# One fixed order for a hybrid layer: the mixer split by tokens between chunks 1 and 2, its second part placed between the expert gathers of tiles 0 and 1

## The chip, the cores and the metric

The kernel runs on one core of a Trainium2 chip, as one program with five engines that work side by side: TensorE (PE, matmul; PEld are its weight loads), VectorE (DVE), ScalarE (ACT), GpSimd (POOL) and SyncE (SP). Each engine has its own instruction stream, runs it strictly in order, and waits on semaphores for the others. The metric is the device time of one execution in microseconds (us), lower is better.

## What is computed

One decoder layer over a prompt of 1024 tokens, and one step for 8 sample tokens. Model width is 1024 and all data are float32. The reference, cut to what matters:

```python
h = rmsnorm(x); proj = h @ w_in
# 4 heads, chunk after chunk of tokens: each chunk needs the state that the one before left
o_a, s_gla = gla(q_a, k_a, v_a, log_a, s_gla)           # gated linear attention
qk, conv   = causal_conv([bq, bk], conv)                # width 4, then silu
o_b, c, n  = mlstm(q_b, k_b, bv, gates, c, n, m)
x = x + (sigmoid(gate_a) * o_a + sigmoid(gate_b) * o_b) @ w_out
# PEER: 8 heads, each picks 16 of 16384 experts for each token
q = rmsnorm(x) @ wq; s = q . subkeys                    # two sides of 128 keys
eidx, g = top16 of the 16 x 16 sums of the best 16 keys of each side, softmax
a = gelu(x_n . peer_u[eidx])                            # 128 rows of 1024 for each token
x = x + sum(g * a * peer_v[eidx])                       # 128 rows of 1024 for each token
y = rmsnorm(x)
```

The outputs are y for both groups and the final states of the mixer.

## The kernel before

Tokens are cut into 8 chunks (in the PEER part: tiles) of 128; the 8 sample tokens are tile 8. There are three parts, one behind the other, with a barrier of all engines at the end of the first and of the second.

**norm1_and_gates** normalises x and stores h, transposed, in DRAM.

**mixer** loops over the 4 heads. A head begins with the sample tokens and the projection of chunk 0, and then takes 8 steps, one for each chunk. In step n TensorE transposes what it projected before (`t1`), projects chunk n+1 in five groups of columns (g = 0 to 4, 512 columns wide, the last 256), and between these multiplies for the attention of chunk n: `s2` (scores and the product with the old state), `s3` (numerator and new state), `s4` (transposes of the mixed result). Its order is t1, p0, p1, s2, p2, s3, p3, p4, s4. VectorE prepares decays, convolves, takes reciprocals and norms; ScalarE copies out of PSUM and takes exponentials. The result of a chunk goes to `mixT_d` in DRAM. The input weights of the next head (2 MB a group, 1 MB for the last) are loaded while the last chunk of a head is worked on, w_out (4 MB) after the last head.

**peer** follows one list, `peer_schedule()`, that every engine walks in the same order, each taking the items that are its own: `out` (mix times w_out), `norm2`, `hT`, and for each of 8 search heads `q`, `qT`, `sc`, `best`, `sums`, `pick`; then `softmax` and `idxT`. This is the search of a tile. An item `u` is one gather of 128 rows of peer_u (0.5 MB, issued by GpSimd, one row for each token) and its dot product with h on VectorE. An item `v` is one gather of 128 rows of peer_v for one token, which TensorE multiplies with a column of weights out of `Z`, as a 128x32 product for each half of the width, into one of four 32-column groups of `acc`. There are four buffers for U rows (RU) and six for V rows (RV). GpSimd issues gathers in list order and waits only until the buffer of a gather is free. Period i of the list holds V of tile i, U of tile i+1 and the search of tile i+2; at its end stand `gelu`, `weigh`, `wT`, `squares`, `final`, `fill` and `start`. Only the V product is quoted:

```python
elif what == "v":
    turn, s, j = v_turn[n, k], k // NSUB, k % NSUB
    ...
    pe.wait_ge(v_loaded[turn % RV], 16 * (turn // RV) + 16)
    for half in range(2):
        last = nc.tensor.matmul(acc[half][j * SUB:(j + 1) * SUB, :], ...)
    last.then_inc(v_used, 1)
```

## Time and profile before

| | before |
|---|---|
| time, median of 3 runs | 4928.02 us (4924.79 to 4939.13) |
| the profiled execution | 4917.18 us, its span 4915.5 us |
| TensorE busy | 3810.6 us (78%) |
| VectorE busy | 2952.9 us (60%) |
| ScalarE busy | 437.3 us (9%) |
| GpSimd busy | 2278.9 us (46%) |
| moved | 1213 MB, 1124 MB of it by GpSimd's queue |

The page's 40 slices are 123 us each. A digit is the busy share of a slice in tenths, DMA is the mean busy share of the 16 DMA engines. Rows of a timeline give the start, the duration, the engine, the line of the kernel, the operation, the written and the read names, and the count of instructions; a bracket gives the idle time ahead and what ended it. A float32 matmul shows as two instructions. The names with `a_`, `b_` and `c_` belong to the three parts.

### The profile page before, as it was taken

To read this page: it belongs to the slowest core of one execution; us is meant where nothing else is said; L and a number is where in the kernel's file an instruction comes from. 1 tells how busy PE (TensorE), PEld (TensorE's weight loads), DVE (VectorE), ACT (ScalarE), POOL (GpSimd) and SP (SyncE) were. 2 spreads that over 40 slices of the span, in tenths; PEclk is the share of its full clock that TensorE was granted. 3 is DMA by queue.
4 is the path that set the end of the run, shared out by engine and by line. 5 is a ranking of instruction groups with operands and counts; after the bars stand their busy time and mean duration, and the time that the engine had idled before them with its cause. 6 is when DMAs were issued, how large, how long until landed. Compare 5 with 4: busy or idle time off the path is not lost.

```text
span 4915.5 us, 38276 instructions
## 1 busy us (share of the span) xinstructions
PE 3810.6 (78%) x11459; PEld 1541.3 (31%) x11459; DVE 2952.9 (60%) x7681; ACT 437.3 (9%) x1045; POOL 2278.9 (46%) x2121
## 2 busy tenths in 40 slices
PE   5699899899999853157777777767777777777789
PEld 3355355355445432112222222222222222211122
DVE  4466656646656658866666666656666656666620
ACT  2112112112212200000000000000000000000000
POOL 0000000000000014567767767767767767777765
PEclk7799999999989976589999999999989999999999
DMA  4210410410410146789999999999999999999999
GB/s 149 56 44 19 125 38 25 124 37 20 129 37 19 44 173 205 244 299 372 383 350 380 386 340 380 379 340 384 378 347 386 374 344 374 375 365 376 377 351 344
DMA packets 387569, 1213.27 MB, mean 247 GB/s; under 512 B 60792, under 2 KB 101296, under 8 KB 386392
## 3 DMA queue, kind: packets, MB, share of 16 engines
q0 software_dynamic: 308112, 1124.21, 61.2%
q1 hardware_dynamic: 79304, 87.29, 5.7%
q8 instruction: 64, 1.05, 0.1%
q14 instruction: 89, 0.73, 0.0%
HBM read 1181.66 MB, written 29.14 MB: 246 GB/s over the span
## 4 chain that ended last, share of the span: by engine, by line
POOL 23%; DMA 17%; PE 12%; issue 8%; DVE 6%; ACT 0%; SPq 0%; DVEq 0%; ACTq 0%; POOLq 0%
DMA weights<-in_peer_v,c_idxT 13%; POOL weights L1588 12%; POOL c_ub L1588 11%; PE c_acc L1710 7%; DMA c_ub<-in_peer_u,c_idx 3%; PE c_po L1636 2%; DVE c_ub L1902 2%; PE c_pq L1659 1%; DMA weights<-mixT_d 1%; PE c_acc L1700 1%; DVE c_hot L1855 0%; DVE c_hot L1851 0%; DVE c_es L1857 0%; DVE c_yt L1879 0%; PE c_po L1719 0%
## 5 line engine op out<-in xcount | busy, mean ns | idle before, releaser
L1710 PE MATMUL c_acc<-weights,c_Z 128*32 128x512 f32 x4096 | 1721.0, 602 | 532.8 <-DMA weights<-in_peer_v,c_idxT 530.5
L1902 DVE CUSTOM_DVE_ANT_0 c_ub<-c_ub,c_h 128x1024 f32<-128x1024 f32 x1024 | 1242.6, 1224 | 936.0 <-DMA c_ub<-in_peer_u,c_idx 930.5
L1588 POOL DMA_INDIRECT weights<-in_peer_v,c_idxT x1024 | 1148.8, 1122 | 413.1 <-issue 213.6
L1588 POOL DMA_INDIRECT c_ub<-in_peer_u,c_idx x1024 | 1068.6, 1044 | 509.1 <-issue 295.7
L821 PE MATMUL b_pj<-weights,b_hcB 128*128 128x512 f32 (+1 forms) x2560 | 1025.4, 558 | 1.1 <-ACT b_s_v L1049 1.1
L1710 PEld LDWEIGHTS c_acc<-weights,c_Z 128*32 128x32 f32 x4096 | 346.4, 109 | 1777.8 <-DMA weights<-in_peer_v,c_idxT 1136.7
L821 PEld LDWEIGHTS b_pj<-weights,b_hcB 128*128 128x128 f32 x2560 | 488.5, 192 | 489.1 <-issue 474.4
L482 POOL DMA_DIRECT2D weights<-in_w_in x40 | 36.0, 911 | 1113.9 <-PE b_pj L821 1091.8
L1659 PE MATMUL c_pq<-c_wq,weights 128*128 128x256 f32 (+1 forms) x1152 | 276.8, 395 | 2.3 <-ACT weights L1735 2.3
L1659 PEld LDWEIGHTS c_pq<-c_wq,weights 128*128 128x128 f32 (+1 forms) x1152 | 209.0, 186 | 81.4 <-issue 41.8
L1742 ACT ACTIVATE c_qs<-c_pq 128x256 f32<-128x256 f32 (+1 forms) x72 | 27.5, 382 | 1981.0 <-PE c_pq L1659 1981.0
L887 PE MATMUL b_pj<-weights,hTs 128*8 128x512 f32 (+1 forms) x320 | 141.7, 607 | 46.8 <-DVE b_s_gateA L1233 35.6
L1675 PE MATMUL c_psc<-c_subT,c_qT 128*128 128x128 f32 (+1 forms) x288 | 55.3, 320 | 151.6 <-DVE c_rest L1819 150.7
L1636 PE MATMUL c_po<-weights 128*128 128x512 f32 x256 | 128.6, 662 | 55.4 <-DMA weights<-mixT_d 55.4
L673 POOL DMA_DIRECT2D weights<-in_w_out x1 | 0.9, 882 | 362.7 <-PE b_pj L821 362.7
L1094 DVE TENSOR_SCALAR b_gtmp<-b_eA 128x256 f32<-128x256 f32 x32 | 9.4, 294 | 212.9 <-ACT b_eA L979 212.9
L1153 DVE SCALAR_TENSOR_TENSOR b_y<-b_cbuf,b_taps,b_y 128x128 f32<-128x128 f32 x384 | 109.4, 347 | 12.6 <-ACT b_y L999 10.3
L1161 DVE RECIPROCAL b_ey<-b_ey 128x512 f32<-128x512 f32 x32 | 107.3, 3353 | 1.1
L1675 PEld LDWEIGHTS c_psc<-c_subT,c_qT 128*128 128x128 f32 (+1 forms) x288 | 40.4, 199 | 196.1 <-issue 192.7
L1636 PEld LDWEIGHTS c_po<-weights 128*128 128x128 f32 x256 | 53.4, 214 | 130.8 <-issue 87.3
L1902 DVE DVE_READ_ACCUMULATOR2_ANT c_a<- 128x1 f32 x1024 | 83.5, 82 | 0.0
L1648 PE MATMUL c_po<-ident,c_h 128*128 128x128 f32 (+1 forms) x144 | 29.0, 381 | 69.6 <-DVE c_h L1804 69.6
(340 smaller groups left out, 3085.0 us busy)
## 6 DMA issues: line engine op xcount, KB each, us to landing
weights<-in_w_in POOLq DMA_DIRECT2D x32, 1024.0 KB, 8.1
b_hcB<-hT_d SPq DMA_DIRECT2D x32, 512.0 KB, 3.6
c_ub<-in_peer_u,c_idx POOLq DMA_INDIRECT x1024, 6.1
weights<-in_peer_v,c_idxT POOLq DMA_INDIRECT x1024, 6.2
b_s_C<-in_state_mlstm_c SPq DMA_DIRECT2D x8, 1024.0 KB, 12.7
out_s_c<-b_s_C SPq DMA_DIRECT2D x8, 1024.0 KB
c_wq<-in_peer_wq SPq DMA_DIRECT2D x4, 2048.0 KB, 18.7
a_x<-in_x_prompt SPq DMA_DIRECT2D x8, 512.0 KB, 4.5
```

Of the source, the lines that this page charges most:

```text
L482: pool.dma_start(group_weights(res, g)[:, :, at:at + width], io["w_in"].rearrange("(k p) n -> p k n", p=P)[:, :, bass.ds(first + h * width ...
L821: last = nc.tensor.matmul(pj[g % 2][:, 0:WIDTH[g]], hc[:, b, k, :], w[g][:, k, :], start=(k == 0), stop=(k == KT - 1))
L887: last = nc.tensor.matmul(pj[g % 2][0:NS, 0:WIDTH[g]], res["hTs"][:, k, :], w[g][:, k, :], start=(k == 0), stop=(k == KT - 1))
L1153: last = nc.vector.scalar_tensor_tensor(out=y[:, t, :], in0=cbuf[:, b, t, j:j + P], scalar=taps[:, t // 2, t % 2, j:j + 1], in1=y[:, t, :] ...
L1161: chain(nc.vector.reciprocal(ey[:], ey[:]))
L1588: nc.gpsimd.indirect_dma_start(out=out, out_offset=None, in_=io[table], in_offset=bass.IndirectOffsetOnAxis(ap=at, axis=0)).then_inc(loade ...
L1636: last = nc.tensor.matmul(po[0:rows, k, :], src, wout[:, kt, k * 512:(k + 1) * 512], start=(kt == 0), stop=(kt == KT - 1))
L1659: last = nc.tensor.matmul(pq[0:rows, 0:2 * DK], hT[:, kt, 0:rows], wq[:, kt, k * 2 * DK:(k + 1) * 2 * DK], start=(kt == 0), stop=(kt == KT ...
L1675: last = nc.tensor.matmul(psc[k % 2][0:rows, c * NK:(c + 1) * NK], qT[:, c, 0:rows], subT[:, c, :], start=True, stop=True)
L1700: last = nc.tensor.matmul(to, ident[0:rows, 0:rows], x2[0:rows, b, half * 512:(half + 1) * 512], start=True, stop=False)
L1710: last = nc.tensor.matmul(acc[half][j * SUB:(j + 1) * SUB, :], Z[:, lo:lo + SUB], vb[:, turn % RV, half * 512:(half + 1) * 512], start=Fal ...
L1902: nc.vector.tensor_tensor_reduce(ub[:, turn % RU, :], ub[:, turn % RU, :], h2[:, b, :], 1.0, 0.0, ALU.mult, ALU.add, a[:, b, k:k + 1]).the ...
```

## The change

- The mixer's loop now takes only chunks 0 and 1 of each head (C0 = 2), and the sample tokens, in the order of before. It stores the states S and C and the last three columns ahead of the convolution in DRAM. While it ends, GpSimd's queue loads w_out and 5/8 of peer_wq.
- The 24 steps that remain (chunks 2 to 7 of four heads) are items of the PEER list: `merged_schedule()` deals out the search of tile 1, all mixer items and the search of tile 2, in this order, evenly over the first 248 of the slots that hold U of tile 0, and then V of tile 0 with U of tile 1. One slot is one U row, or one V and one U row. There is only one order for all engines.
- The step's order on TensorE is t1, p0, p1, p2, s2, p3, s3, p4, s4.
- All mixer loads of this part, the input weights for all four heads too, are issued by SyncE. Mixer and search share one arena (`extra`) and the weight area, so that the mixer's loads wait for the end of tile 1's search, and at `search_in` for tile 2 w_out and all of peer_wq are loaded again.
- x + mix and its norm are stored in DRAM (`x2_out`) and loaded again (`h2_in`, `xr_in`), for each tile 4 transfers of 0.5 MB more than before.
- V rows are multiplied in pairs: at an odd k, half 0 of rows k-1 and k, then half 1 of both. RV is 5, not 6. Z holds 64 rows and is filled in quarters.
- From tile 3 on the search items are dealt out over 118 slots, `out` in four parts.

```diff
+C0 = 2
...
-                with pe.Fori(0, CHUNKS // 2 - 1) as j:
-                    step(h, 2 * j, 0, turn + j, turn + j, first_head=h)
-                    step(h, 2 * j + 1, 1, turn + j, turn + j + 1)
-                step(h, CHUNKS - 2, 0, turn + 3, turn + 3)
-                step(h, CHUNKS - 1, 1, turn + 3, None, next_head=next_head)
+                step(h, C0 - 2, 0, turn + C0 // 2 - 1, turn + C0 // 2 - 1, first_head=h)
+                step(h, C0 - 1, 1, turn + C0 // 2 - 1, None, next_head=next_head)
...
-RV = 6
+RV = 5
...
+def mixer_items():
+    order = [("mixer_in", 0, 0)] + [("chunk_in", x, 0) for x in range(2)] + [("gain_in", 0, 0)]
+    order += [("w_in", 0, g) for g in range(NG)] + [("gates_in", x, 0) for x in range(2)] + [("state_in", 0, 0)]
...
+        order += [("pre", m, 0), ("t1", m, 0)]
...
+        order += [("powers", m, 0)] + project(0) + [("conv", m, 0), ("kq", m, 0), ("tap", m, 0)] + ahead(("ev", x, 0))
+        order += project(1) + [("y", m, j) for j in range(1, CONV)] + [("ey", m, 0)] + ahead(("ev", x, 1))
+        order += project(2) + [("qk", m, 0), ("s2", m, 0)] + ahead(("ev", x, 2))
+        order += project(3) + [("s2e", m, 0), ("att", m, 0)] + ahead(("gate", x, 2))
+        order += [("s3", m, 0), ("num", m, 0), ("squares2", m, 0), ("cst", m, 0)] + project(4)
+        order += [("mix", m, 0)] + ahead(("ev", x, 3)) + [("s4", m, 0)] + ahead(("ev", x, 4))
+        order += [("mT", m, 0), ("mix_out", m, 0)]
...
+def merged_schedule():
...
+    for n in range(1, C0):
+        first += prepare_items(n)
+    first += mixer_items() + prepare_items(C0)
...
+    until = C0 * SLOTS - 8
+    at = 0
+    for s, slot in enumerate(slots):
+        period = s // SLOTS - 1
+        if s < until:
+            share = len(first) * (s + 1) // until
+            order += first[at:share]
+            at = share
...
+        order += slot
+    return order
...
+            def search_in(n):
+                if n:
+                    sp.wait_ge(mT_done, STEPS)
+                    sp.wait_ge(mix_stored, 16 * STEPS)
+                    sp.wait_ge(state_stored, 48 * HEADS)
+                    sp.wait_ge(conv_stored, 32 * HEADS)
+                    sp.dma_start(wout, io["w_out"].rearrange("(k p) n -> p k n", p=P)).then_inc(wout_again, 16)
...
                 elif what == "v":
...
-                    for half in range(2):
-                        last = nc.tensor.matmul(acc[half][j * SUB:(j + 1) * SUB, :], Z[:, lo:lo + SUB],
-                                                vb[:, turn % RV, half * 512:(half + 1) * 512],
-                                                start=False, stop=(s == SUB - 1), tile_position=(0, j * SUB))
-                    last.then_inc(v_used, 1)
+                    if k % 2 == 0:
+                        continue
...
+                    for half in range(2):
+                        for o in (k - 1, k):
+                            turn, s, j, at = v_turn[n, o], o // NSUB, o % NSUB, o % ZT
+                            if half == 0:
+                                pe.wait_ge(v_loaded[turn % RV], 16 * (turn // RV) + 16)
+                            lo = at * SUB + SUB - 1 - s
+                            last = nc.tensor.matmul(acc[half][j * SUB:(j + 1) * SUB, :], Z[:, lo:lo + SUB],
+                                                    vb[:, turn % RV, half * 512:(half + 1) * 512],
+                                                    start=False, stop=(s == SUB - 1), tile_position=(0, j * SUB))
+                            if half == 1:
+                                last.then_inc(v_used, 1)
```

TensorE, from s3 of a step to the first projection of the next, before (L865 to L870 are s3, L821 the projections, L877 is s4, L834 and L836 are t1):

```order
84 L866 MATMUL b_pgla<-b_S,b_q 128x256
85 L867 MATMUL b_pgla<-b_qkv,b_attT 128x256
86 L868 MATMUL b_trA<-b_qkv,b_klast 128x256
87 L869 MATMUL b_pint<-b_v,b_kw 128x257
88 L870 MATMUL b_trB<-b_v,b_kw 128x257
89 L821 MATMUL b_pj<-weights,b_hcB 128x512 x8
90 L821 MATMUL b_pj<-weights,b_hcB 128x256 x8
91 L877 MATMUL b_p<-ident,b_mix 128x128 x2
```

Two groups of columns, 512 and 256 wide, stand between s3 and s4. The same place in the changed kernel, a step of the list among V rows (L2049 to L2057 are s3, L2015 the projections, L2063 is s4, L2025 and L2027 are t1, L2077 is a pair of V rows; c_extra is the arena):

```order
565 L2053 MATMUL c_pY<-c_extra 128x256
566 L2054 MATMUL c_pY<-c_extra 128x256
567 L2055 MATMUL c_pY<-c_extra 128x256
568 L2057 MATMUL c_pZ<-c_extra 128x256 x2
569 L2015 MATMUL c_pj<-weights,c_extra 128x256 x8
570 L2063 MATMUL c_pW<-ident,c_extra 128x128 x2
571 L2077 MATMUL c_acc<-c_vb,c_Z 32x512 x4
572 L2025 MATMUL c_pW<-ident,c_extra 128x128 x4
573 L2027 MATMUL c_pY<-ident,c_extra 128x128 x2
574 L2015 MATMUL c_pj<-weights,c_extra 128x512 x4
575 L2077 MATMUL c_acc<-c_vb,c_Z 32x512 x4
```

The group of 512 columns that stood between s3 and s4 is now ahead of s3; only the one of 256 is left there, and in some steps a pair of V rows.

VectorE in the changed kernel, behind s3 of a step (L2378 to L2382 are `num`, L2387 and L2389 `cst`, L2395 begins `mix`, L2441 is a U row and the read of its sum):

```order
1146 L2378 TENSOR_TENSOR c_extra<-c_pW,c_extra 128x257
1147 L2379 SCALAR_TENSOR_TENSOR c_extra<-c_extra 128x1
1148 L2381 TENSOR_TENSOR c_extra<-c_extra,gates 128x1
1149 L2382 RECIPROCAL c_extra<-c_extra 128x1
1150 L2387 SCALAR_TENSOR_TENSOR c_extra<-c_extra,c_pZ 128x256 x2
1151 L2389 SCALAR_TENSOR_TENSOR c_extra<-c_extra,c_pW 128x2
1152 L2441 ISA c_ub,c_a<-c_ub,c_h 128x1024
1153 L2441 ISA c_a 128x1
1154 L2395 SCALAR_TENSOR_TENSOR c_extra<-c_extra,c_pY 128x256
```

Before, these operations followed each other with nothing between; now a U row stands in them. SyncE's queue at the end of the mixer's second part in the changed kernel:

```order
331 L1838 DMA out_p_gla<-c_extra 128x256
332 L1839 DMA out_p_c<-c_extra 128x2x256
333 L1840 DMA out_p_n<-c_extra 128x2x1
334 L1728 DMA weights<-in_w_out 128x8x1024
335 L1729 DMA weights<-in_peer_wq 128x5x2048
336 L1734 DMA c_extra<-in_norm_g 128x1024
337 L1735 DMA c_extra<-in_peer_wq 128x3x2048
338 L1741 DMA c_extra<-in_x_prompt 128x1024
339 L1742 DMA c_extra<-mixT_d 128x1024
```

The tile's mixT, which `out` of tile 2 waits for, stands behind the loads of w_out and peer_wq, and these behind the stores of the last state.

## Rows read from the trace of the kernel before

**Rows 1.** The page: its first line and the 40 slices.
```profile
span 4915.5 us, 38276 instructions
...
PE   5699899899999853157777777767777777777789
...
DMA  4210410410410146789999999999999999999999
```

**Rows 2.** Windows: busy us of PE, PEld, DVE, ACT, POOL; PEclk, DMA share, GB/s.
```profile
2540.00:2620.00 80.00, 61.93 (x171) 18.92 (x169) 51.56 (x128) 1.53 (x4) 62.26 (x58) 1.00 1.00 383
...
4790.00:4830.00 40.00, 36.49 (x104) 9.29 (x104) 4.99 (x12) 0.20 (x1) 29.76 (x30) 1.00 1.01 386
```

**Rows 3.** Timeline of TensorE, start and duration in us, one mixer step.
```profile
725.64 10.48 PE L821 MATMUL b_pj<-weights,b_hcB 128*128 128x512 f32 x32
735.97 0.38 PE L877 MATMUL b_p<-ident,b_mix 128*128 128x128 f32 x2
...
736.84 13.90 PE L821 MATMUL b_pj<-weights,b_hcB 128*128 128x512 f32 x32
...
772.95 0.38 PE L877 MATMUL b_p<-ident,b_mix 128*128 128x128 f32 x2
```

**Rows 4.** Timeline of VectorE in the same step.
```profile
736.90 0.17 DVE L1120 TENSOR_SCALAR b_gc<-gates 128x4 f32 x1 [0.22 <-issue]
...
750.13 0.42 DVE L1163 SCALAR_TENSOR_TENSOR b_qkT<-b_y,b_ey 128x256 f32<-128x256 f32 x1
...
764.36 0.43 DVE L1176 TENSOR_TENSOR b_num<-b_pnum,b_inter 128x257 f32<-128x257 f32 x1
...
770.67 0.29 DVE L1108 TENSOR_SCALAR b_gtmp<-b_eB 128x256 f32<-128x256 f32 x1
...
773.24 0.42 DVE L1113 TENSOR_TENSOR b_gateB<-b_gateB,b_gainB 128x256 f32<-128x256 f32 x1
```

**Rows 5.** The page, costliest groups: one U row on VectorE.
```profile
L1902 DVE CUSTOM_DVE_ANT_0 c_ub<-c_ub,c_h 128x1024 f32<-128x1024 f32 x1024 | 1242.6, 1224 | 936.0 <-DMA c_ub<-in_peer_u,c_idx 930.5
```

**Rows 6.** Timeline of TensorE: two V rows (x8) between other products.
```profile
2512.77 1.92 PE L1710 MATMUL c_acc<-weights,c_Z 128*32 128x512 f32 x8
2514.61 7.13 PE L1636 MATMUL c_po<-weights 128*128 128x512 f32 x16
```

**Rows 7.** Windows of 3 us around an idle TensorE, columns as in rows 2.
```profile
2525.00:2528.00 3.00, 0.33 (x2) 0.00 (x0) 2.68 (x10) 0.00 (x0) 2.08 (x4) 1.00 0.67 187
2528.00:2531.00 3.00, 2.67 (x12) 2.67 (x13) 2.81 (x6) 0.00 (x0) 2.69 (x2) 0.52 0.94 309
```

**Rows 8.** Timeline of TensorE: tile 0's start, and two equal query products.
```profile
1736.18 15.69 PE L1636 MATMUL c_po<-weights 128*128 128x512 f32 x32 [16.43 <-DMA weights<-mixT_d]
...
1763.73 5.28 PE L1659 MATMUL c_pq<-c_wq,weights 128*128 128x256 f32 x16 [1.33 <-ACT weights L1735]
1770.03 3.62 PE L1659 MATMUL c_pq<-c_wq,weights 128*128 128x256 f32 x16
```

**Rows 9.** Timeline of VectorE: the last softmax row of tile 0.
```profile
1874.60 0.29 DVE L1868 TENSOR_TENSOR c_g<-c_tvm,c_gsum 128x128 f32<-128x128 f32 x1
```

**Rows 10.** Timeline of TensorE (first row) and chain of waits: starts of three periods.
```profile
2122.54 3.27 PE L1700 MATMUL c_acc<-c_x,ident 128*128 128x512 f32 x4
...
2490.42 3.74 PE c_acc L1700 x4
...
2857.42 3.76 PE c_acc L1700 x4
```

**Rows 11.** Chain of waits: a U gather alone, and one V row under load.
```profile
1908.47 5.29 DMA c_ub<-in_peer_u,c_idx
...
2709.59 6.02 DMA weights<-in_peer_v,c_idxT
2715.66 1.92 PE c_acc L1710 x4
```

**Rows 12.** Waits of GpSimd, 2860 to 2900 us: us in total, times, longest.
```profile
POOL weights L1588 <- PE c_acc L1710: 15.7, 2, 11.4
```

More of the change, by code:

```diff
@@ L1381, in peer_schedule @@
-        if i + 1 < CHUNKS:
-            order += [("gelu", i + 1, 0), lead[0], ("weigh", i + 1, 0), lead[1], ("wT", i + 1, 0)]
+                slot.append(("u", i + 1, k))
+            slots.append(slot)
+        lead = [[("u", i + 2, k)] for k in range(V_LAG)] if i + 2 < CHUNKS else [[]] * V_LAG
+        n = i + 1
+        ends = []
+        if n < CHUNKS:
+            ends += [("gelu", n, 0)] + lead[0] + [("weigh", n, 0)] + lead[1] + [("wT", n, 0)]
         if i >= 0:
-            order += [("squares", i, 0)]
@@ L1407, in peer @@
+        comb = take(1)
+        mixA, mix = take(DV), take(DV)
+        mixT = take(2 * P).rearrange("p (k t) -> p k t", k=2)
         subT = sb("subT", [P, 2, NK])
[L1408 removed]
+        xr = sb("xr", [P, D])
         h2 = sb("h2", [P, 2, D])
[L1411 to L1414 removed]
@@ L1923, in _ @@
                         .then_inc(w_sel_done, 1)
+                elif what == "pre":
+                    before_step(n)
+                elif what == "conv":
+                    convolve_in(n)
+                elif what == "kq":
+                    decayed(n)
+                elif what == "y":
+                    dve.wait_ge(tap_done, n + 1)
+                    for t in range(4):
+                        last = nc.vector.scalar_tensor_tensor(
+                            out=y[:, t, :], in0=cbuf[:, t, k:k + P],
+                            scalar=taps[:, t // 2, 2 * (n // C1) + t % 2, k:k + 1],
+                            in1=y[:, t, :], op0=ALU.mult, op1=ALU.add)
+                    if k < CONV - 1:
+                        step_chain(last)
+                    else:
+                        last.then_inc(yconv_done, 1)
+                elif what == "qk":
+                    silu(n)
+                elif what == "att":
+                    masked(n)
+                elif what == "gate":
+                    gate(n, k)
+                elif what == "num":
+                    numerator(n)
+                elif what == "cst":
+                    update_c(n)
+                elif what == "mix":
+                    mix_heads(n)
 def build(nc, io):
```

870 lines of the change are left out of this document (663 added, 207 removed).

## Prediction, written before the changed kernel ran

> **What bounds the kernel now.** I read the page first, then windows of each stage, then the timelines of one mixer step, then the chain of waits around the ends of periods. In the 40 slices [rows 1] the two limits can be seen one behind the other: up to slice 14 TensorE has 8s and 9s while DMA has 0 to 4; from slice 19 on DMA has 9s and TensorE 7s. In mid-period GpSimd issues 58 gathers in 80 us, 1.38 us each, at a DMA share of 1.00 and 383 GB/s [rows 2]: the gathers are bound by the DMA engines. A mixer step takes 36.98 us, from s4 to s4 [rows 3]. So there is something to gain: 363 gathers (107 U rows of tile 0, 128 V rows and 128 U rows) could run under 24 mixer steps. The question is what the shared order costs.
>
> **What is replaced.** Tile 0's search ends at 1874.9 [rows 9] and the V period of tile 1 starts at 2490.4 [rows 10]: 615.5 us. With 24 steps of 36.98 us (887.5) that is 1503 us. I now build the same content in the new order.
>
> *A step.* TensorE's matmuls stay 36.98 us, plus 0.3 for two products of one column that were part of the wider ones (an estimate from the 0.6 us of a 257-column pair). What changes is what stands between s3 and s4. Before, it was two groups, 725.64 to 735.97, 10.3 us [rows 3]; now it is the 256-wide group alone, a third of that, 3.4 us. VectorE's work behind s3 (numerator, C, S, norm, mix) takes 764.36 to 770.67, 6.3 us [rows 4], and now contains one U row or two, on average 1.3 of 1.22 us [rows 5], so 1.6; with two hand-offs 8.2 us. So TensorE idles 4.8 us in each step where it had cover to spare. The copy mT must now be finished ahead of t1, because both use one bank: 0.8 us (copy 0.4 and hand-offs). After an idle time of 3 us the granted clock was 0.52 in the next 3 us, so 1.2 GHz instead of 2.4 [rows 7], and the same product took 5.28 us after a pause and 3.62 us a little later [rows 8]: 1.6 us. Sum: 36.98 + 0.3 + 4.8 + 0.8 + 1.6 = **44.5 us** with U rows alone. Can VectorE make it longer? From mix to the input of s2 it has the second gate (770.67 to 773.66, 3.0), the span 736.90 to 750.55 (13.65) [rows 4] and six U rows (7.3): 24.0 us. TensorE needs 0.9 + 0.8 + 1.6 and three projections of 6.95 [rows 3]: 24.1 us. So they tie; each further wait on VectorE would show.
>
> *V rows in a step.* Two V rows ready together cost 2512.77 to 2514.61, 1.84 us, between other products [rows 6]. With a pair at every other slot about 3.25 pairs stand ahead of s3 in a step, 6.0 us; the others lie in the idle time behind p4. So **50.5 us** with U and V rows. That a pair costs what one row costs (1.92 us [rows 11]) is seen only where both rows are ready; if the pairs don't overlap it is 3.7 us for each, +66 us over 11 steps, and this is an upper bound.
>
> *The 24 steps.* By the list, steps 0 to 8 have 9 U rows each (9 x 44.5 = 400), steps 9 to 11 have 12 U rows in all (130), steps 12 to 22 have 9 U and 9 V rows (11 x 50.5 = 556), and step 23 has no projection (39, bound by VectorE): 1125 us, so the steps cost 238 us more than before, and hide the gathers.
>
> *What the shared order can't hide.* The search of a tile took 1736.2 to 1874.9, 138.7 us, with 21 U rows (25.6) [rows 8, 9]; before, the searches of tiles 1 and 2 lay under gathers. Now each is dealt out over 16 slots: 113.1 plus 12 U rows (14.6), 128 us, and TensorE is nearly idle in it. Twice: 256. At the mixer's entry the projection of its first chunk has nothing beside it: 2.25 times 13.9, 31 us [rows 3]; the weights can be loaded only after tile 1's search: 2 MB of weights and 1 MB of h at 383 GB/s are 8 us, a latency of 5.3 [rows 11], and 10 for the 35 issues of small loads on SyncE (my allowance): 55. At the exit `out` of tile 2 waits for w_out, all of peer_wq, x and mixT, 14.2 MB, at 383 GB/s 37 us, behind the stores of the last state (11, an allowance): 48. All V rows queue behind that `out` on TensorE, so GpSimd stops when five buffers are full. Loads of S and C at three changes of head and the end of the first period: 14. The last 9 slots and the end of the period: 21.
>
> Sum of the new stretch: 1125 + 256 + 55 + 48 + 14 + 21 = 1519 us against 1503: **+16**.
>
> *Ahead of it.* Semaphores are cleared behind a further barrier, and tile 0's mixT is queued behind 4.2 MB (11 us) of weights: **+15**.
>
> *Full periods behind it.* A period takes 367.0 us [rows 10], of which 256 x 1.38 = 353 are gathers. Four more transfers of 0.5 MB are 5.5 us. At the end of a period GpSimd waited 15.7 us for V buffers [rows 12], while TensorE did `out` in two blocks of 7 us behind a late mixT; with four parts and an earlier issue I take 5.5 us back. Zero for six periods, between -10 and +10 each.
>
> *Five buffers and pairs.* GpSimd may issue row n when row n-5 is used. With pairs an odd row frees only together with its partner, so two pairs, four rows, pass in one round of 0.3 (GpSimd) + landing + 1.9 (products). In a full period the round is 0.3 + 6.0 + 1.9 = 8.2 us [rows 11] against 4 x 2 x 1.38 = 11.0 that the DMA engines need: hidden. In the last period, V rows alone, it isn't: with 5.3 us for a landing [rows 11] 7.5 us for four rows, 1.88 each, against 1.33 before (30 in 40 us [rows 2]). That is 0.55 x 128 = 70, less 15 as the 16 gathers for the sample tokens fit between: **+55**. With 6.0 us it would be 77, and nothing if landings were much shorter.
> The row of the trace says 5.3 us for a lone gather of 0.5 MB. The Trainium skill ("DMA: Bandwidth & Descriptors", section on the anatomy of one DMA from GpSimd) gives 2.0 us plus the bytes at 436 GB/s, an estimate of 3.2 us here. By that the round were 5.4 us, 1.35 a row, and the term +2 instead of +55. The trace doesn't agree with it, and the sum goes by the trace.
>
> **Sum.** 4917 + 16 + 15 + 0 + 55 = 5003 for the profiled execution, which lies 11 us under the median of the runs shown; so **5015 us**, 1.8% slower than 4928.
>
> **Rivals.**
> 1. *The tail of a step stays covered (faster).* If the work behind s3 takes no longer than p4 and a V pair (3.4 to 5.2 us instead of 8.2), the idle time and the clock loss go: 38.1 us for a step with U rows, 44.1 with V, -6.4 us x 23, about -147, or 4870 us. For it speaks that VectorE is at only 6 tenths in the mixer, and that ScalarE and TensorE are free to run ahead. Against it: every engine takes the list in order, and s4 needs the mix. It decides the sign when the average of the 24 steps falls under some 42.5 us (now 47).
> 2. *The V ring doesn't bind in the last period (still slower).* Landings are short enough when few gathers are under way, as for U rows at low load; -53 us: 4960 us. It is this that the skill's figure would make of the last period.
> 3. *Both rings stall TensorE and VectorE in the shared part too (slower still).* The tie of 24.0 and 24.1 us breaks, waits of VectorE for the table loads, for S and C, and query products of 3.6 us in front of a pair use up the 2.8 us of slack in full periods: +3 us a step and +5 a period, about +100: 5110 us. What speaks against it is that four U buffers are a lead of some 16 us in the steps.
>
> **Chances.** Forecast 0.5, rival 1 0.22, rival 2 0.12, rival 3 0.16. What a measurement tells from no change is 0.3%, 15 us. Faster comes from rival 1 nearly alone: 0.22. Within 0.3% lies what is between rivals 1 and 2: 0.08. Slower: 0.70. The range must leave out 2 in 10: the lower half of rival 1 and the upper half of rival 3, so 4880 to 5115 us. The forecast's own range is 4960 to 5070.
>
> **What would show it.** In the profile of the changed kernel: t1 to t1 in the shared part at 44 to 45 us with U rows alone and about 50 with V rows; TensorE idle for some 5 us ahead of L2063, released by VectorE's mix, and a granted clock under 1 behind it; the two searches at 128 us each with TensorE nearly idle; a wait of `out` of tile 2 of more than 35 us for DMA; full periods of 367 us; and in the last period V gathers at 1.9 us each, with GpSimd waiting for L2077. Wrong would be the prediction above all if steps take under 42 us, or if the pairs cost 3.7 us each.

## The result

The changed kernel takes 4985.26 us (median of 4 runs, 4976.49 to 4995.90) against 4926.41 us (4921.07 to 4939.13) of the kernel before on the same chip: ratio 1.0118, interval 1.0092 to 1.0143. It is 1.2% slower. The profiled execution is the one of 4995.9 us, with a span of 4994.0 us, 78.5 us longer than the span of before.

First the page's line of the span and its slices, which answer to [rows 1].

```profile
span 4994.0 us, 37361 instructions
...
PE   5789885538879889896566667677677777666677
...
PEclk7799897778989999998779989989989899888799
DMA  4243234325454557655589999999999999999988
```

In slices 10 to 15 DMA has 4s and 5s under the mixer, where it had 4, 1 and 0 in turn. But it stays at 9 only from slice 22 on, three slices later than before. Next the timeline of TensorE in one shared step, which answers to [rows 3].

```profile
1302.85 0.44 PE L2063 MATMUL c_pW<-ident,c_extra 128*128 128x128 f32 x2 [4.30 <-DVE c_extra L2405]
1303.97 1.09 PE L2025 MATMUL c_pW<-ident,c_extra 128*128 128x128 f32 x4 [0.68 <-ACT c_extra L2174]
1305.28 21.70 PE L2015 MATMUL c_pj<-weights,c_extra 128*128 128x512 f32 x48
...
1329.41 7.03 PE L2015 MATMUL c_pj<-weights,c_extra 128*128 128x512 f32 x16
...
1338.46 1.03 PE L2057 MATMUL c_pZ<-c_extra 128*128 128x256 f32 x4
1339.32 3.62 PE L2015 MATMUL c_pj<-weights,c_extra 128*128 128x256 f32 x16
1347.23 0.44 PE L2063 MATMUL c_pW<-ident,c_extra 128*128 128x128 f32 x2 [4.29 <-DVE c_extra L2405]
```

From s4 (L2063) to s4 it is 44.38 us. TensorE stands idle for 4.3 us ahead of s4, until VectorE's mix, as only the 256-wide group (3.62) lies behind s3. The transposes behind it (L2025) take 1.09 us where they take 0.63 at full clock. Outside the changes of head, steps with U rows alone take 43.1 to 47.0 us, those with U and V rows 49.0 to 53.1.

The same engine in a step with V rows, around s4:

```profile
1933.96 1.89 PE L2015 MATMUL c_pj<-weights,c_extra 128*128 128x256 f32 x8
1935.78 1.91 PE L2077 MATMUL c_acc<-c_vb,c_Z 128*32 128x512 f32 x8
1937.62 1.99 PE L2015 MATMUL c_pj<-weights,c_extra 128*128 128x256 f32 x8
1942.06 0.69 PE L2063 MATMUL c_pW<-ident,c_extra 128*128 128x128 f32 x2 [2.45 <-DVE c_extra L2405]
1942.68 3.27 PE L2077 MATMUL c_acc<-c_vb,c_Z 128*32 128x512 f32 x8
1945.88 0.66 PE L2025 MATMUL c_pW<-ident,c_extra 128*128 128x128 f32 x4
```

A pair (L2077, x8) takes 1.91 us. One of them lies in the gap behind s3 and costs nothing; another stands behind s4 and takes 3.27 us. Two windows, around that pair and behind it, show the granted clock (columns as in [rows 2]):

```profile
1942.70:1945.80 3.10, 3.10 (x9) 0.54 (x8) 3.00 (x6) 0.58 (x2) 0.94 (x1) 0.56 0.97 358
1946.00:1949.00 3.00, 3.00 (x12) 1.73 (x13) 2.93 (x9) 0.00 (x0) 2.48 (x2) 1.00 0.82 252
```

It is 0.56, near the level of 1.2 GHz, behind the idle time, and 1.00, 2.4 GHz, in the 3 us after.

The two ends of the shared stretch (TensorE), and the waits of the stretch for the columns that the convolution carries over (us in total, times, longest):

```profile
844.64 16.52 PE L1939 MATMUL c_pj<-weights,c_extra 128*128 128x512 f32 x32 [23.93 <-DMA c_extra<-mixT_d]
...
1100.45 0.47 PE L1987 MATMUL c_pY<-ident,c_idxf 128*128 128x128 f32 x1 [16.68 <-DVE c_idx L2294]
1137.44 34.08 PE L2015 MATMUL c_pj<-weights,c_extra 128*128 128x512 f32 x80 [36.52 <-DMA weights<-in_w_in]
...
2349.13 0.69 PE L2063 MATMUL c_pW<-ident,c_extra 128*128 128x128 f32 x2 [5.95 <-DVE c_extra L2405]
2398.80 9.11 PE L1939 MATMUL c_pj<-weights,c_extra 128*128 128x512 f32 x16 [48.98 <-issue]
```
```profile
DVE c_extra L2326 <- DMA c_extra<-tail_d: 46.3, 3, 17.7
```

With the starts of periods (L2001 at 2543.45 and, six periods on, 4748.41), this gives the account of the 78.5 us. The stretch is 1560 us long, from the last index transpose of tile 0's search (983.80) to 2543.45:

| part of the trace | predicted | measured |
|---|---|---|
| ahead of tile 1's search (984) | +15 | -4 |
| searches of tiles 1 and 2 | 2 x 128 | 116.7 + 118.0 |
| entry (1100.45 to t1 at 1171.36) | 55 | 70.9 |
| 24 steps, without what follows | 1125 | 1138 |
| three changes of head, first period's end | 14 | 40 |
| exit (s4 to `out` of tile 2) | 48 | 49.7 |
| last slots, end of the period | 21 | 26.7 |
| stretch in all, against 1503 | +16 | +57 |
| six full periods | 0 | -4 (2205.0 against 2208.7) |
| last period | +55 | +29 (245.6 against 216.4) |

### The profile page after: what moved, and what is told of

Its sections match the earlier page's. It is cut to its first block, busy times and chain, and to the rows that moved or that the text cites. A ratio compares the mean times of both kernels' runs of the same rounds, so it can differ in the third digit from the quotient of the medians.

```text
span 4994.0 us, 37361 instructions
## 1 busy us (share of the span) xinstructions
PE 3668.7 (73%) x11555; PEld 1495.5 (30%) x11555; DVE 2934.7 (59%) x7683; ACT 442.0 (9%) x1069; POOL 2251.7 (45%) x2122
## 4 chain that ended last, share of the span: by engine, by line
PE 27%; POOL 20%; DMA 15%; DVE 11%; issue 10%; SPq 1%; ACT 0%; DVEq 0%; POOLq 0%; ACTq 0%
PE c_pj L2015 13%; DMA c_vb<-in_peer_v,c_idxT 12%; POOL c_vb L1897 11%; POOL c_ub L1897 9%; PE c_acc L2077 6%; PE c_pj L1939 2%; DVE c_ub L2441 2%; DMA c_ub<-in_peer_u,c_idx 1%; PE c_pW L1964 1%; DMA out_p_n<-c_extra 1%; PE c_acc L2001 1%; PE c_pY L2034 0%; PE c_pZ L2057 0%; PE c_pZ L2042 0%; DVE c_extra L2290 0%
## 5 line engine op out<-in xcount | busy, mean ns | idle before, releaser
L2077 PE MATMUL c_acc<-c_vb,c_Z 128*32 128x512 f32 x4096 | 1509.8, 681 | 641.0 <-DMA c_vb<-in_peer_v,c_idxT 639.4
L2441 DVE CUSTOM_DVE_ANT_0 c_ub<-c_ub,c_h 128x1024 f32<-128x1024 f32 x1024 | 1242.2, 1223 | 817.0 <-DMA c_ub<-in_peer_u,c_idx 812.1
L1897 POOL DMA_INDIRECT c_vb<-in_peer_v,c_idxT x1024 | 1126.2, 1100 | 755.1 <-PE c_acc L2077 522.3
L2015 PE MATMUL c_pj<-weights,c_extra 128*128 128x512 f32 (+1 forms) x1920 | 787.6, 566 | 60.7 <-DMA weights<-in_w_in 36.5
L2077 PEld LDWEIGHTS c_acc<-c_vb,c_Z 128*32 128x32 f32 x4096 | 267.3, 116 | 1701.8 <-DMA c_vb<-in_peer_v,c_idxT 1213.0
L2015 PEld LDWEIGHTS c_pj<-weights,c_extra 128*128 128x128 f32 x1920 | 371.7, 196 | 450.7 <-issue 439.8
L823 PE MATMUL b_pj<-weights,b_hcB 128*128 128x512 f32 (+1 forms) x640 | 273.0, 584 | 1.1 <-ACT b_s_v L1048 1.1
L1939 PE MATMUL c_pj<-weights,c_extra 128*128 128x512 f32 x256 | 133.8, 677 | 103.4 <-issue 79.5
L1964 PE MATMUL c_pW<-weights,c_extra 128*128 128x256 f32 (+1 forms) x720 | 187.3, 411 | 4.0 <-ACT c_extra L2105 4.0
L823 PEld LDWEIGHTS b_pj<-weights,b_hcB 128*128 128x128 f32 x640 | 126.3, 200 | 133.8 <-issue 130.5
L1964 PEld LDWEIGHTS c_pW<-weights,c_extra 128*128 128x128 f32 (+1 forms) x720 | 133.2, 193 | 75.1 <-issue 53.8
L1939 PEld LDWEIGHTS c_pj<-weights,c_extra 128*128 128x128 f32 x256 | 53.6, 218 | 183.4 <-issue 183.4
L2378 DVE TENSOR_TENSOR c_extra<-c_pW,c_extra 128x257 f32<-128x257 f32 x24 | 10.2, 426 | 147.1 <-PE c_pZ L2057 147.1
L2063 PE MATMUL c_pW<-ident,c_extra 128*128 128x128 f32 x48 | 13.5, 374 | 96.4 <-DVE c_extra L2405 96.4
## 6 DMA issues: line engine op xcount, KB each, us to landing
c_extra<-in_peer_wq SPq DMA_DIRECT2D x2, 3072.0 KB, 20.4
```

Source lines behind the costliest of these rows:

```text
L823: last = nc.tensor.matmul(pj[g % 2][:, 0:WIDTH[g]], hc[:, b, k, :], w[g][:, k, :], start=(k == 0), stop=(k == KT - 1))
L1897: nc.gpsimd.indirect_dma_start(out=out, out_offset=None, in_=io[table], in_offset=bass.IndirectOffsetOnAxis(ap=at, axis=0)).then_inc(loade ...
L1939: last = nc.tensor.matmul(pj[half][0:rows, :], src, wout[:, kt, half * 512:(half + 1) * 512], start=(kt == 0), stop=(kt == KT - 1))
L1964: last = nc.tensor.matmul(pW[0:rows, 0:2 * DK], hT[:, kt, 0:rows], from_wq[:, k * 2 * DK:(k + 1) * 2 * DK], start=(kt == 0), stop=(kt == K ...
L2015: last = nc.tensor.matmul(pj[g_ % 2][:, 0:WIDTH[g_]], hc[:, b, kt, :], w[g_][:, kt, :], start=(kt == 0), stop=(kt == KT - 1))
L2441: nc.vector.tensor_tensor_reduce(ub[:, turn % RU, :], ub[:, turn % RU, :], h2[:, b, :], 1.0, 0.0, ALU.mult, ALU.add, a[:, b, k:k + 1]).the ...
```

## The experiments

Each ratio is to the kernel before, run beside it; the changed kernel's own is 1.0118 (1.0092 to 1.0143). The kernel before had medians between 4912 and 4926 us in these comparisons, so a difference between the medians of two edits can be off by up to 14 us; by ratios it is often smaller, and both are given where it matters. Steps are from t1 to t1.

**Order e1_order and e1c_s3first.** Products of the next chunk in another place of a step (p2, p3: the groups 2 and 3). The order of the changed kernel is p0 p1 p2 s2 p3 s3 p4 s4. The cuts show the lines that are new (`ahead(("gate", x, 2))` is VectorE's gate of group 2).

```diff
 # e1_order: p0 p1 s2 p2 s3 p3 p4 s4
+order += [("qk", m, 0), ("s2", m, 0)] + project(2) + [("s2e", m, 0), ("att", m, 0)]
+order += ahead(("ev", x, 2)) + ahead(("gate", x, 2)) + [("s3", m, 0)] + project(3)
 # e1c_s3first: p0 p1 p2 s2 s3 p3 p4 s4
+order += project(2) + [("qk", m, 0), ("s2", m, 0)] + ahead(("ev", x, 2))
+order += [("s2e", m, 0), ("att", m, 0), ("s3", m, 0)] + ahead(("gate", x, 2)) + project(3)
```

> The changed kernel with TensorE's products of a shared step in the order of the kernel before: products of group 2 behind s2, of group 3 behind s3 (p0 p1 s2 p2 s3 p3 p4 s4 instead of p0 p1 p2 s2 p3 s3 p4 s4). Theory of the prediction (TensorE's sum plus what stands uncovered behind s3): p3 and p4 together last 10.4 us and cover VectorE's 8.2 us, so the idle time ahead of s4 and the half clock go, steps 44.4 -> about 38 to 39, 24 steps give -130 us, about 4855 us. Rival (a loop through both engines sets the step: VectorE from mix to the input of s2, s2, what stands between s2 and s3 on TensorE, s3, VectorE's tail to mix): the 7 us between s2 and s3 are there as before, so steps stay at 44 to 45 and the idle time only moves ahead of s2; time 4985 within 15 us.

> The changed kernel with s3 straight behind s2, both other groups of products behind s3 (p0 p1 p2 s2 s3 p3 p4 s4). Theory of the loop: the 7 us of p3 between s2 and s3 shrink to the 1.2 us of the attention masks with their hand-offs; the loop is 24 + 2.6 + 1.2 + 3.0 + 8.2 = 39 us and TensorE's own sum 39.3, so steps with U rows alone take 39.5 to 41 us, with U and V rows (6 us of pairs on TensorE) 45 to 47: 23 steps at -4 to -5 us, about 4880 us. Theory of the prediction (uncovered tail): the same as for the other order, about 38 to 39 us for a step, 4855 us. Rival (VectorE's own work with its U rows is the bound): no gain, 4985 us.

e1_order took 4962.71 us, ratio 1.0078 (1.0049 to 1.0107); e1c_s3first 4889.85 us, 0.9934 (0.9912 to 0.9957). TensorE in one step of e1_order, then of e1c_s3first:

```profile
1304.39 0.38 PE L2063 MATMUL c_pW<-ident,c_extra 128*128 128x128 f32 x2
...
1306.19 13.90 PE L2015 MATMUL c_pj<-weights,c_extra 128*128 128x512 f32 x32
1325.77 1.56 PE L2034 MATMUL c_pY<-c_extra 128*32 128x32 f32 x8 [5.68 <-DVE c_extra L2345]
```
```profile
1308.57 1.03 PE L2042 MATMUL c_pZ<-c_extra 128*128 128x257 f32 x4
1310.75 0.67 PE L2049 MATMUL c_pW<-c_extra 128*128 128x257 f32 x2 [1.15 <-DVE c_extra L2354]
...
1313.87 10.48 PE L2015 MATMUL c_pj<-weights,c_extra 128*128 128x512 f32 x32
1324.19 0.38 PE L2063 MATMUL c_pW<-ident,c_extra 128*128 128x128 f32 x2
1325.30 0.63 PE L2025 MATMUL c_pW<-ident,c_extra 128*128 128x128 f32 x4 [0.73 <-ACT c_extra L2174]
```

With the tail covered (e1_order) the idle time ahead of s4 is gone, and 5.7 us of it stand ahead of s2 instead, until VectorE's input of s2 (L2345). The low clock moved with it: from s2 to p2 it is 4.33 us at a granted clock of 0.53, where the changed kernel takes 2.50 (1326.91 to 1329.41). Its steps with U rows alone take 44.0 to 48.1 us, no less than before the edit; the one step in which VectorE has no U row at all (1643.9 to 1682.3) takes 38.4, where the changed kernel's takes 43.7. So the U rows are part of what is waited for.

What VectorE itself waits for in this edit shows the loop. Rows of VectorE and TensorE (s3 ends with L2057, L2378 begins the numerator), the wait summed over the stretch (us in total, times, longest), and the window of s2 (columns as in [rows 2]):

```profile
1291.93 0.30 DVE L2363 TENSOR_SCALAR c_extra<-c_extra 128x256 f32<-128x256 f32 x1 [6.98 <-ACT c_extra L2150]
...
1293.21 1.03 PE L2057 MATMUL c_pZ<-c_extra 128*128 128x256 f32 x4
...
1296.58 0.42 DVE L2378 TENSOR_TENSOR c_extra<-c_pW,c_extra 128x257 f32<-128x257 f32 x1
```
```profile
DVE c_extra L2363 <- ACT c_extra L2150: 159.1, 23, 8.0
```
```profile
1325.77:1330.10 4.33, 4.33 (x20) 3.96 (x20) 1.09 (x2) 0.00 (x0) 0.94 (x1) 0.53 0.28 81
```

VectorE's gate of group 2 stands between the masks and the numerator, as in the changed kernel, but p2, which it needs, is now behind s2. VectorE idles 7 us a step until ScalarE's exponential of p2 (L2150), does the gate and a U row, and only then the numerator, 2.3 us after s3 has ended. From this gate to the next input of s2 VectorE takes 33.8 us (1291.93 to 1325.72), s2, p2 and the exponential the other 13.6 of a step of 47.5. So the loop runs s2, p2, gate, VectorE's tail, mix, input of s2. s3, which the rival had in it, ends 2.3 us too early to bind: the rival's length was near, its way through was not quite this one. For the time it expected 4985 within 15, and 4963 came, 20 us less than the changed kernel by ratios as well, as steps with V rows fell from 51 to 47 us; two changes of head grew, to 67.1 and 67.4 us from 58.9 and 62.5.

In e1c_s3first TensorE waits 0.73 and 1.15 us a step and is itself the bound: steps with U rows alone take 39.7 us. Two theories come near it. The loop's was 39.5 to 41 us a step and 4880 in all; the prediction's was 38 to 39 and 4855, and its sum, with the idle time and the low clock gone and the 1.15 us of waiting between s2 and s3 that it left out, gives 44.4 - 4.3 - 1.6 + 1.15 = 39.7 us a step. The 1.6 is seen here: from s4 to s2 TensorE takes 24.06 us in the changed kernel and 22.49 in this one. How much of the gain comes from the cover behind s3 and how much from the empty place between s2 and s3 isn't separated; an order with p2 behind s2 and its gate behind the numerator wasn't run. The prediction's picture of a step fits the changed kernel and e1c_s3first, not e1_order.

**One V row at a time (e2_single).**

```diff
-if k % 2 == 0:
-    continue
...
-for o in (k - 1, k):
+for o in (k,):
```

> The changed kernel with the V rows multiplied one by one (five buffers as before). Theory of the prediction: in the last period a buffer comes free with its own row, the round of 0.3 + 5.3 + 1.9 us passes five rows, so 1.4 to 1.5 us a row instead of 1.7: the last period 245.6 -> 215 to 225 us. In the shared part a row costs 1.9 us as a pair does, so steps with V rows grow by 4 rows of 1.9, 5 to 6 us: 11 steps +60. Full periods: V rows take 128 x 1.9 = 243 of 367 us on TensorE beside 65 of search: nothing to +5 each. Sum +15 to +60: about 5020 us. Rival (the pairs only save TensorE time that it has anyway in the shared part): steps unchanged, the last period's gain alone, 4960 us.

4988.45 us, ratio 1.0127 (1.0095 to 1.0159): no difference to the changed kernel. Its parts differ, though. Nine steps with V rows that end no head take 55.6 us on average instead of 51.2. Six full periods take 362.2 us each instead of 367.5 (2584.24 to 4757.65), and the last one 238.3 instead of 245.6. So with five buffers the pairs give 41 us up to the first full period (2584.24 against 2543.45) and lose 39 behind it. The last period gave only 7 of the 20 to 30 us expected: TensorE has a row every 1.6 us there, and is 94 to 96% busy between 4870 and 4950.

**The store of n (e3_head).**

```diff
+order += [("n_copy", m // C1, 0), ("state_out", m // C1, 0)]   # ahead of s4 and of the store of mixT
...
-after(sp, state_stored, 48 * h)      # S, C and n of the last head
+after(sp, state_stored, 32 * h)      # S and C
+after(sp, n_copied, h)               # n copied by ScalarE, stored from the copy
```

> The changed kernel, but at the end of a head the column n of C is copied by ScalarE and stored from the copy, the loads of the next head's S and C wait for the stores of S and C alone, and these stores are issued ahead of the store of mixT. Theory: the store of n (256 numbers of 4 bytes, 12 us to its end) holds back the loads of S and C and with them the convolution of the next head's first step, which is why each change of head costs 12 to 13 us more than a step; three of them should fall to 0 to 3 us, and the end of the last head gives 8 to 10: -35 to -45 us, about 4945 us. Rival: the loads themselves (tail and C behind the gathers in the DMA queues, 4 us and more) hold it back, and only 3 to 5 us a head go: 4970 us.

4968.49 us, 1.0088 (1.0062 to 1.0114): -17 us by medians and -15 by ratios, the rival's number, though the two intervals overlap. In the traces the three changes of head give 12 us, and the first full period starts 12.7 us earlier. Changes of head went from 57.9, 58.9 and 62.5 to 53.9, 57.0 and 56.6 us. VectorE in the changed kernel and in this one, the first copy of the convolution:

```profile
1461.45 0.18 DVE L2326 COPY c_extra<-c_extra 128x12 f32<-128x12 f32 x1 [13.42 <-DMA c_extra<-tail_d]
```
```profile
1453.53 0.17 DVE L2337 COPY c_extra<-c_extra 128x12 f32<-128x12 f32 x1 [7.29 <-DMA c_extra<-tail_d]
```

The wait fell from 13.4 to 7.3 us. The rest is the stores of S and C and the loads behind them, one after the other. The edit did two things: the stores of S and C are issued 3.4 us ahead of s4 instead of 3.5 behind it, and from C's store to the next load it is 9.8 us instead of 13.1. So of the 10 us by which the loads came earlier some 3 belong to the store of n and 7 to the earlier issue.

**Loads issued earlier (e4_loads).**

The lines that matter:

```diff
 # entry: groups 0 and 1 of the weights behind out of tile 1; the loads of taps last
+first[at:at] = [("w_in", 0, 0), ("w_in", 0, 1)]
 # change of head: the carried columns with a semaphore of their own, loaded ahead of mix
+order += [("tail_in", m // C1 + 1, 0)]
 # exit: w_out and five eighths of peer_wq behind the last projection; x and mixT first
+if m == STEPS - 2:
+    order += [("wout_in", C0, 0)]
```

> The changed kernel with loads issued earlier in three places. Entry: the weights of groups 0 and 1 behind out of tile 1 (under its search), the 18 loads of taps last. Head: the twelve columns that the convolution carries over get a semaphore of their own and are loaded as soon as the old ones are used. Exit: w_out and five eighths of peer_wq under the last step, x and mixT ahead of the rest. Theory (SyncE's one queue and its waits hold back what was ready long before): entry 71 -> 40 to 48 us, each of three head changes 10 to 13 us less, exit 49 -> 12 to 20 us; together -85 to -100, about 4893 us. Rival for the head changes (S and C of the next head are late for s2 as well): they fall by 5 us only. Rival for the entry: the loads under the search slow the search of tile 1 by what they give, 4915 us.

4888.20 us, 0.9951 (0.9932 to 0.9970): 97 us less than the changed kernel by medians, 82 by ratios; in the traces the first full period starts 93 us earlier. TensorE at the entry and the exit:

```profile
1096.70 0.47 PE L2014 MATMUL c_pY<-ident,c_idxf 128*128 128x128 f32 x1 [15.54 <-DVE c_idx L2321]
1102.62 34.26 PE L2042 MATMUL c_pj<-weights,c_extra 128*128 128x512 f32 x80 [5.45 <-DMA c_extra<-hT_d]
...
2283.86 0.69 PE L2090 MATMUL c_pW<-ident,c_extra 128*128 128x128 f32 x2 [5.92 <-DVE c_extra L2432]
2301.89 9.60 PE L1966 MATMUL c_pj<-weights,c_extra 128*128 128x512 f32 x16 [17.34 <-issue]
```

The entry takes 40.0 us instead of 70.9, the exit 18.0 instead of 49.7, and the steps that end a head 45.6, 49.3 and 50.2 us, no longer than their neighbours. The rival for the head changes fell (they gave 10 to 12 us each, not 5), and so did the one for the entry: tile 1's search takes 116.9 us with the loads under it, 116.7 without.

**Six V buffers (e5_rv6).**

```diff
-RV = 5
+RV = 6
```

> The changed kernel with six V buffers instead of five, V rows still in pairs. Theory of the ring: with six buffers the round of 8.2 us passes three pairs' worth less one row, five to six rows, so in the last period 1.38 to 1.45 us a row instead of 1.7: the last period 245.6 -> 210 to 220 us; full periods, where single rows took 361 instead of 367.5 us, fall to 361 too: -25 and six times -6, about 4925 us. Rival (pairs themselves, or the DMA engines, set the rate; the sixth buffer is idle): last period 240 or more and full periods unchanged, 4980 us.

4929.64 us, 1.0046 (1.0027 to 1.0065): 56 us less than the changed kernel by medians, 35 by ratios. The last period takes 217.3 us and full ones 361.1, 66 us less together in the two traces. Stretches of the last period with V rows alone, of the changed kernel and of this one (columns as in [rows 2]), and the waits for V buffers in the five full periods from 2911.88 and from 2901.32 on (us in total, times, longest), in the same order:

```profile
4870.00:4910.00 40.00, 30.93 (x96) 6.07 (x91) 1.59 (x4) 0.20 (x1) 22.68 (x25) 0.99 0.91 315
```
```profile
4829.00:4869.00 40.00, 35.24 (x109) 7.55 (x107) 0.00 (x0) 0.00 (x0) 25.24 (x28) 1.00 0.96 350
```
```profile
POOL c_vb L1897 <- PE c_acc L2077: 83.8, 122, 9.1
```
```profile
POOL c_vb L1897 <- PE c_acc L2077: 55.1, 110, 6.0
```

25 gathers in 40 us are 1.60 us each, at a DMA share of 0.91; 28 are 1.43, at 0.96. With five buffers the ring was the bound of the last period; with six GpSimd still waits up to 1 us for a pair there, but V rows come about as fast as in the kernel before. In full periods the waits fall by 5.7 us a period, nearly the whole of 6.4. They don't lie in mid-period: 8 of 11 us a period (counting waits above 0.5 us) are in its first tenth, where `out` stands between two pairs on TensorE (2915.23 and 2929.74): GpSimd waits 9.0 us there in the changed kernel and 4.4 with six buffers.

**Pairs in the kernel before (b1_pairs, b2_rv5).** Its product of V rows as in the changed kernel; nothing else, and then with five buffers as well.

```diff
-                    turn, s, j = v_turn[n, k], k // NSUB, k % NSUB
+                    if k % 2 == 0:
+                        continue
...
+                        for o in (k - 1, k):
-RV = 6
+RV = 5      # b2_rv5 alone
```

> The kernel before, with V rows multiplied in pairs and its six V buffers: the pairs alone. Theory (a pair costs TensorE what a row costs, and with six buffers the round of the buffers is hidden behind the DMA engines' 11 us for four rows): full periods stay within 3 us of 367.2, the last period within 5 us of 216.4, the time within 15 us of the kernel before. Rival (the pairs free TensorE at the ends of periods): -3 to -6 a full period, -20 to -40. Rival on the other side (pairs hold buffers longer): +3 to +6 a period, +20 to +40.

> The kernel before, with pairs and five V buffers. Theory of the ring (five buffers, freed by pairs, cost 6 us a full period as 367.5 against 361.2 in the changed kernel, and 25 to 30 us in the last period): seven full periods +6 each and the last +28, together +60 to +75 us. Rival (the 6 us of the changed kernel come from its four-part projection and further loads between the gathers, not from the ring): only the last period grows, +25 to +30 us.

b1_pairs took 4917.50 us, 1.0005 (0.9984 to 1.0025): pairs alone change nothing; seven full periods take 367.3 us each (368.1 before), the last 216.6. b2_rv5 took 4970.73 us, 1.0104 (1.0072 to 1.0137): 371.6 us for a full period and 250.7 for the last, so 4.3 and 34 us for the buffer. The ring costs in full periods too, less than I wrote down. Five buffers instead of six alone make the kernel before 1.0% slower, nearly as much as the whole change does.

**The search of tile 2 over more slots (e6_spread).**

```diff
-share = len(first) * (s + 1) // until
+hunt = until - 44          # from this slot on the search of tile 2; before, it got some 16
...
+share = (head_ * (s + 1) // hunt if s < hunt else
+         head_ + (len(first) - head_) * (s + 1 - hunt) // 44)
```

> The changed kernel with the search of tile 2 dealt over 44 slots of gathers instead of 16; search of tile 1 and mixer share the other 204. Theory (V pairs cost TensorE 1.84 us each inside the steps and nothing inside the search): 14 pairs leave the steps, -26 us; 28 U rows leave the steps (-1.22 each where they stand in the loop) and enter the search (+1.22 each on VectorE): -20 to -30, about 4960 us. Rival (the search becomes longer by all its new rows, the steps don't get shorter, as they are a loop of VectorE and TensorE with pairs in its gaps): +10 to +30 us.

4963.28 us, 1.0108 (1.0083 to 1.0133). By medians -22 us, by ratios -5, and the intervals of the ratios overlap, so no gain is shown. In the trace the 23 steps take 1090.0 us instead of 1141.0, and from `out` of tile 2 to the next period 174.2 instead of 144.7, and the exit ahead of it 58.9 instead of 49.7; that V gathers share it is the likely reason, not a tested one. By the trace the next period starts 10 us earlier (2533.32 against 2543.45), so the rows do leave the steps (51 us), and come back in the search and the exit (39 us).

**All four together (c1_all), then V rows one by one (c2_single), then the even dealing again (c3_even).** s3 first, earlier loads, six buffers, 44 slots.

> All four edits together on the changed kernel: s3 straight behind s2, the earlier loads, six V buffers, the search of tile 2 over 44 slots. If they add up: 4985 - 95 - 90 - 60 - 25 = 4715 us, 4.3% below the kernel before. Rival (they share a gain: with fewer steps under the rows the search becomes the bound, or V gathers in the dense part meet the DMA limit): 4780 us.

> The kernel with all four edits and six buffers, V rows multiplied one by one. Theory (in the shared steps TensorE, not VectorE, is now the bound: a pair less costs 1.9 us): with some 3 pairs a step inside TensorE's sum, 11 steps with V rows grow by 5 to 6 us each, +55 to +65 us; full periods and the last one as with pairs: 4737 -> 4795. Rival (the pairs stand in gaps that the loop through VectorE leaves): 4745 us or less.

> The kernel with all four edits, but the search of tile 2 dealt evenly with the rest again (16 slots instead of 44). Theory: with s3 first the steps are bound by TensorE (39.7 us whether or not VectorE has U rows), so a U row is free in a step and costs 1.22 us in the search, while a V row costs 0.92 in a step and nothing in the search; 28 slots back into the steps give 28 x (1.22 - 0.92) = 8 us: 4729 us. Rival (the 22 us that this edit gave on the changed kernel add up in any order): 4760 us.

c1_all took 4737.38 us, ratio 0.9645 (0.9619 to 0.9672): 3.6% faster than the kernel before, and nearly 5% faster than the changed one. By medians 248 of the 270 us expected came, by ratios 233; the four gains one by one are 270 by medians and 213 by ratios, so whether they add up fully can't be told. From its page:

```profile
span 4741.3 us, 37371 instructions
...
DMA  4242243335473448658999999999999999999998
```

DMA stays at 9 two slices earlier than in the changed kernel. Its steps, the change of head among them, take 39.7 to 40.5 us with U rows alone and 44.4 to 47.8 with V rows.

c2_single took 4791.81 us, 0.9752 (0.9701 to 0.9802). Its ten steps with V rows take 52.4 us on average, those of c1_all 46.5: 5.9 us a step, 59 us, and the time grew by 54. In the steps the pairs are worth what the prediction took for them (6 us a step). Behind the steps they give nothing: one by one, full periods take 361.3 us instead of 362.1, and the last one 211.4 instead of 217.9.

c3_even took 4751.93 us, 0.9670 (0.9646 to 0.9694), between the 4729 and the 4760 us of the two theories, and its interval overlaps with that of c1_all. In the traces its first full period starts 12 us later than in c1_all (2363.28 against 2350.97), and its last one at the same time (4523.05 against 4523.31). So neither theory is shown: they lie 8 us below c1_all and 22 above, too close together for these runs.

## Why the prediction came out right, and where its terms did not

The forecast was 5015 us, 1.8% slower; it became 4985, 1.2% slower, within its own range of 4960 to 5070. The mechanisms were there, but part of the nearness is luck, terms that offset each other: ahead -19, stretch +41, full periods -4, last period -26, in all -8 on 5003 for the profiled execution.

**A step, 44.5 us: right.** 44.4 in the row shown: 4.3 us idle ahead of s4 (4.8 written), 0.68 for the copy mT (0.8), and 1.6 for the clock behind it (1.6): 24.06 us from s4 to s2, against 22.49 in e1c_s3first, where TensorE doesn't idle ahead of s4. The 24 steps came to 1138 instead of 1125, as some take 46 to 47. That is 1177.8 us from 1171.36 to 2349.13 less the 40 of the stalls: 57.9 less 45.8, 58.9 and 62.5 less 51.2, and 52.5 less 44 for the step with the first period's end.

**The tie of VectorE and TensorE: nearly.** I had 24.0 and 24.1 us. TensorE took 24.06 us from s4 (1302.85) to s2 (1326.91); VectorE from the end of its mix to the input of s2 some 22, so in the step shown TensorE came last, by 2 us. Rival 1 priced a covered tail at -6.4 us a step and 4870 us in all, by TensorE's sum alone. Run as e1_order, the covered tail gave 4963, because p2 and its gate then lie in VectorE's way; run as e1c_s3first, where they don't, it gave -4.7 us a step and 4890. So rival 1's price is fair where VectorE has slack, and far off where it hasn't.

**V rows in a step: right.** 50.5 written, 51.2 measured; the pair at 1.84 (1.91 measured), in the step shown one of them free behind s3, one dearer behind s4.

**Head changes, 14 us: mis-sized, 40.** I counted loads of S and C alone. In the trace they wait for the stores of S, C and n, and the convolution waits for twelve columns that ride behind them. Taking these out of the queue (e4_loads) removed the excess.

**Entry, 55 us: mis-sized, 71.** I allowed 10 us for SyncE's small loads; these 18 of the taps took 20. Exit, 48: right (49.7). **Searches, 128 us: 117 and 118.** With nine U rows fewer they are 21 to 22 us shorter than tile 0's, not the 11 of nine times 1.22; what else tile 0's search holds was not taken apart.

**Ahead of it, +15: -4.** Barrier and queue cost 7.5 us (24.6 from the last s4 to `out` of tile 0, 17.1 before). The 24 steps that left the first part took 37.5 us each by the times of that s4 (1719.07 before, 820.02 now), not 36.98.

**Full periods, 0: right as a sum, wrong in its parts.** I took the ring for hidden (8.2 against 11.0 us), and in mid-period it is; but five buffers cost 4.3 us a period in the kernel before and 6.4 in the changed one (367.5 against 361.1), at the start of periods, where GpSimd has filled the buffers and TensorE frees none while it waits for `out` and does its first part. The sum left the fifth buffer out at that place. And the new order gives about 7 (361.1 with six buffers against 368.1), where I had written a gain of 5.5 and a cost of as much. Which of the moved items gives them was not tried.

**Last period, +55: mechanism right, size 29.** Behind the last U gather of the sample tokens a V gather was issued every 1.67 us (68 in 113.6 us), not every 1.88. GpSimd's waits and TensorE's pairs show why:

```profile
4799.90 2.31 PE L2077 MATMUL c_acc<-c_vb,c_Z 128*32 128x512 f32 x8 [0.78 <-DMA c_vb<-in_peer_v,c_idxT]
4801.24 0.94 POOL L1897 DMA_INDIRECT c_vb<-in_peer_v,c_idxT  x1 [1.69 <-PE c_acc L2077]
...
4804.00 0.94 POOL L1897 DMA_INDIRECT c_vb<-in_peer_v,c_idxT  x1 [0.58 <-PE c_acc L2077]
...
4809.53 2.28 PE L2077 MATMUL c_acc<-c_vb,c_Z 128*32 128x512 f32 x8 [0.58 <-DMA c_vb<-in_peer_v,c_idxT]
```

A gather follows 1.34 us behind the start of a pair (4801.24 less 4799.90), where the round had 1.9 for the products and 0.3 for GpSimd: the even row's buffer comes free before the pair ends. From the gather of 4801.24 to the pair that uses it (4806.44) it is 5.2 us, from that of 4804.00 to its pair 5.5, as the row of 5.3 had it. 1.34 + 5.3 for four rows is 1.66 us a row. So the landing was right, and rival 2, short landings, was not; the mis-sized term is the 2.2 us.
The base was off as well: the 1.33 us of [rows 2] come from a stretch that holds U gathers of the sample tokens, and behind these the kernel before issues a V gather every 1.40 us (68 in 95.3 us). Over the whole last period its gathers are 1.45 us apart, those of the changed kernel 1.65, and 0.21 x 138 is the 29 us. That 1.67 less 1.33, times 128, less the allowance of 15, comes to 28.5 too is chance.
The Trainium skill ("DMA: Bandwidth & Descriptors", anatomy of one DMA) would give an estimate of 3.2 us for this landing. This trace does not agree with it: it has 5.2 and 5.5 us from the gather to its pair. By the estimate five buffers would have cost nothing here.

**Rival 3** (both rings stall TensorE, 5110 us) did not come as a whole, but two of its parts did: the convolution's waits for loaded columns (46.3 us at three changes of head), and some 6 us a full period for the V ring.

## What to carry to other kernels

In a fixed order shared by several engines, follow the loop of one step through all of them before pricing a gap. Covering one gap can move the idle time to the next wait of the same loop (e1_order), and an edit that moves TensorE's products also moves what VectorE and ScalarE do with them. Loads and stores that ride in one queue behind a semaphore for several of them are cheap to separate, and gave as much here (97 us by medians, 82 by ratios) as the better order of the products (95 and 91), and more than the sixth buffer (56 and 35). Count a ring of buffers in pairs when it is freed in pairs, and let the busiest stretch and the place where nothing is freed, not the mean, say whether it is deep enough.
